# A decoder trunk of two layers: loops and branches of the layers and of the first pass over the experts written out as straight code

### What does this kernel compute?

```python
def _swiglu(h, w1, w3, w2):
    return (jax.nn.silu(h @ w1) * (h @ w3)) @ w2
...
    for e in range(N_EXPERTS):
        out = out + combine[:, e:e + 1] * _swiglu(tok, w1[e], w3[e], w2[e])
...
    for l in range(DEPTH):
        mod = (cond @ ada_w[l] + ada_b[l])[:, None, :]
        sh1, sc1, g1, sh2, sc2, g2 = jnp.split(mod, 6, axis=-1)
        lam_init = 0.8 - 0.6 * math.exp(-0.3 * l)
        h = _rmsnorm(x, norm1_g[l]) * (1.0 + sc1) + sh1
        x = x + g1 * _hybrid_mixer(h, positions, w_in[l], ...)
        h = _rmsnorm(x, norm2_g[l]) * (1.0 + sc2) + sh2
        if l % 2 == 0:
            f = _swiglu(h, ffn_w1[l // 2], ffn_w3[l // 2], ffn_w2[l // 2])
        else:
            f = _moe(h, router_w[l // 2], router_b[l // 2], moe_w1[l // 2], moe_w3[l // 2], moe_w2[l // 2])
        x = x + g2 * f
    return _rmsnorm(x, final_norm_g)
```

### Which lines change?

The loop over `l` becomes a loop of the program that writes the kernel, on all five engines, so each engine has both layers one behind the other, and branches on `l` become a choice at build time. The first pass over the experts is written out in the same way, four pairs one behind the other, on TensorE, ScalarE and VectorE; all their waits are for constants. The second pass keeps its loop over the pairs and stands, for these three engines, under one branch on the number of passes, which is read behind the first pass and no longer ahead of it. SyncE keeps its loop over the pairs' loads. No operation on data is added or taken away.

```diff
--- before.py
+++ after.py
+        def when(eng, holds):
+
+            def run(work):
+                if isinstance(holds, bool):
+                    if holds:
+                        work()
+                else:
+                    with eng.If(holds):
+                        work()
+            return run
...
         @block.sync
...
-            with sp.Fori(0, L) as l:
-
-                with sp.If(l > 0):
+            for l in range(L):
+
+                if l > 0:
                     sp.wait_ge(params_ready, 1)
...
         @block.tensor
...
-            with pe.Fori(0, L) as l:
+            for l in range(L):
...
-                with pe.If(l < 1):
+                if l < 1:
 
                     for g in range(FG + 1):
...
             pe.wait_ge(shift_ready, 1)
-            pe.wait_ge(npass_ready, 1)
-            npass = pe.value_load(npass_i[0:1, 0:1], min_val=1, max_val=2)
-            with pe.Fori(0, npass) as p:
+            def expert_pass(p):
...
-                with pe.Fori(0, PAIRS) as pair:
+                def one_pair(pair):
                     it = p * PAIRS + pair
...
-                            with pe.If(pair > 0):
+                            @when(pe, pair > 0)
+                            def _():
                                 scatter(it - 1, 2 * pair)
-                            with pe.If(pair < 1):
+                            @when(pe, pair < 1)
+                            def _():
                                 pe.wait_ge(selw_ready, p + 1)
                                 gather_few(EXPERTS - 1)
...
+                if p == 0:
+                    for pair in range(PAIRS):
+                        one_pair(pair)
+                else:
+                    with pe.Fori(0, PAIRS) as pair:
+                        one_pair(pair)
                 scatter(p * PAIRS + PAIRS - 1, 0)
+
+            expert_pass(0)
+            pe.wait_ge(npass_ready, 1)
+            npass = pe.value_load(npass_i[0:1, 0:1], min_val=1, max_val=2)
+            with pe.If(npass > 1):
+                expert_pass(1)
...
         @block.scalar
...
-            with act.Fori(0, L) as l:
+            for l in range(L):
...
         @block.vector
...
-            with dve.Fori(0, L) as l:
+            for l in range(L):
...
-                before_scaled = step_no[0]
-                with dve.If(l > 0):
+                if l > 0:
                     scaled_x()
-                step_no[0] = before_scaled
-                with dve.If(l < 1):
+                if l < 1:
...
             split(0, 1)
-            dve.wait_ge(npass_ready, 1)
-            npass = dve.value_load(npass_i[0:1, 0:1], min_val=1, max_val=2)
             dve.sem_clear(vec_order)
             step_no[0] = 0
-            with dve.Fori(0, npass) as p:
-                with dve.If(p > 0):
+            def expert_pass(p):
+                if p > 0:
...
         @block.gpsimd
...
-            with pool.Fori(0, L) as l:
+            for l in range(L):
```

More of the change, by code:

```diff
@@ L633, in _ @@
                                  a["diff_norm_g"][l].rearrange("(n p) -> n p", n=1)).then_inc(rows_loaded, 16)
-                with sp.If(l < 1):
+                if l < 1:
                     for i in range(8):
@@ L809, in unit @@
                             ada(acc, [(n, ada_first[:, n, :]) for n in FIRST_DVE])
-                        with pe.If(l > 0):
+                        if l > 0:
                             pe.wait_ge(ada_summed, ADA_HALVES)
@@ L1146, in turn_weights @@
                     ins.then_inc(selw_turned, 1)
-                with pe.If(p > 0):
+                if p > 0:
                     pe.wait_ge(sel_ready, p + 1)
@@ L1245, in _ @@
                         if g == EG - 1:
-                            with pe.If(pair < PAIRS - 1):
+                            @when(pe, pair < PAIRS - 1)
+                            def _():
                                 pe.wait_ge(e_gtl, it * G2 + G2 - 1 + BEGUN)
@@ L1437, in branch_out @@
                         act.copy(yh[:, n, :], y[:]).then_inc(y_high, 1)
-                with act.If(l < 1):
+                if l < 1:
                     act.wait_ge(params_ready, 1)
@@ L1556, in _, with one_pair @@
                         split(p * PAIRS, first)
-                with act.Fori(0, PAIRS) as pair:
+                def one_pair(pair):
                     it = p * PAIRS + pair
@@ L1595, in _ @@
                         else:
-                            with act.If(pair < PAIRS - 1):
+                            @when(act, pair < PAIRS - 1)
+                            def _():
                                 split(it + 1, j + 3 - NEU)
@@ L1603, in _ @@
                             if part == "b1" and g == 0:
-                                with act.If(pair < 1):
+                                @when(act, pair < 1)
+                                def _():
                                     high_of_few(it)
@@ L1629, in _ @@
                     keep_output(FEW)
+                if p == 0:
+                    for pair in range(PAIRS):
+                        one_pair(pair)
+                else:
+                    with act.Fori(0, PAIRS) as pair:
+                        one_pair(pair)
+            expert_pass(0)
+            act.wait_ge(npass_ready, 1)
+            npass = act.value_load(npass_i[0:1, 0:1], min_val=1, max_val=2)
+            with act.If(npass > 1):
+                expert_pass(1)
             A(rt[:, 98:99], C["eps"], ACT.Sqrt)
@@ L1972, in _ @@
                 step(dve.reciprocal(rstd[:], rstd[:]))
-                before_norm = step_no[0]
-                with dve.If(l > 0):
+                if l > 0:
                     normed(1, 24, 32, ROW["norm2"], False)
-                step_no[0] = before_norm
-                with dve.If(l < 1):
+                if l < 1:
                     normed(1, 24, 32, ROW["norm2"], True)
@@ L2129, in add_output, with one_pair @@
                         ins.then_inc(x_added, 1)
-                with dve.If(p > 0):
+                if p > 0:
                     split(p * PAIRS, 0)
                     split(p * PAIRS, 1)
-                with dve.Fori(0, PAIRS) as pair:
+                def one_pair(pair):
                     it = p * PAIRS + pair
@@ L2166, in _ @@
                         else:
-                            with dve.If(pair < PAIRS - 1):
+                            @when(dve, pair < PAIRS - 1)
+                            def _():
                                 split(it + 1, j + 2 - NEU)
@@ L2174, in _ @@
                                 if g == 0:
-                                    with dve.If(pair < 1):
+                                    @when(dve, pair < 1)
+                                    def _():
                                         low_of_few(it)
                             if part == "d0" and g == EG - 1:
-                                with dve.If(pair < PAIRS - 1):
+                                @when(dve, pair < PAIRS - 1)
+                                def _():
                                     low_of_big(it + 1)
@@ L2188, in _ @@
                                 if g == 0:
-                                    with dve.If(pair > 0):
+                                    @when(dve, pair > 0)
+                                    def _():
                                         add_output(it - 1)
@@ L2194, in _ @@
                     keep_output(FEW)
+                if p == 0:
+                    for pair in range(PAIRS):
+                        one_pair(pair)
+                else:
+                    with dve.Fori(0, PAIRS) as pair:
+                        one_pair(pair)
                 add_output(p * PAIRS + PAIRS - 1)
@@ L2197, in _ @@
                 step_no[0] = 0
+            expert_pass(0)
+            dve.wait_ge(npass_ready, 1)
+            npass = dve.value_load(npass_i[0:1, 0:1], min_val=1, max_val=2)
+            with dve.If(npass > 1):
+                expert_pass(1)
             dve.wait_ge(f_std, 1)
@@ L2264, in mixer_ada @@
                             load_ada(ada_place(i, half) + 2, l, l)
-                with pool.If(l > 0):
+                if l > 0:
                     pool.wait_ge(ada_summed, ADA_HALVES)
@@ L2278, in _ @@
                         pool.tensor_tensor(m, m, (part0, part1)[q % 2][:], ALU.add).then_inc(part_used, 1)
-                with pool.If(l < 1):
+                if l < 1:
                     pool.wait_ge(merged, 4)
```

### What did one profiled run look like?

How to read it: one execution, slowest core, us unless ns; L and a number is a source line. 1 busy time by engine, 2 the same in 40 slices (tenths; PEclk the granted TensorE clock), 3 DMA queues, 4 the chain that set the end, 5 groups by cost and what they waited for, 6 DMA issues and landing times.

```text
span 1886.4 us, 28894 instructions
## 1 busy us (share of the span) xinstructions
PE 1757.6 (93%) x10380; PEld 1532.4 (81%) x10380; DVE 1530.7 (81%) x1310; ACT 1149.3 (61%) x1153; POOL 502.4 (27%) x367
## 2 busy tenths in 40 slices
PE   7998999989997979998699999999999999999997
PEld 6978898889997879988687777877778877788775
DVE  6686885698845898857589997899879999889995
ACT  3363444344443644434378887788877888778874
POOL 0784880268703886822000000000000000000000
PEclk7798999989998989999799999999989999999998
DMA  9564463558745545542399999899999999999992
GB/s 319 161 196 139 161 209 122 170 167 269 255 155 165 190 158 181 184 161 91 111 393 397 398 397 382 333 397 398 397 354 346 397 397 397 374 343 397 397 397 115
DMA packets 256495, 517.29 MB, mean 274 GB/s; under 512 B 16004, under 2 KB 111054, under 8 KB 241998
## 3 DMA queue, kind: packets, MB, share of 16 engines
q1 hardware_dynamic: 244814, 473.22, 69.1%
q0 software_dynamic: 11520, 41.95, 6.3%
HBM read 514.09 MB, written 1.05 MB: 273 GB/s over the span
## 4 chain that ended last, share of the span: by engine, by line
PE 70%; DVE 12%; DMA 8%; issue 6%; ACT 3%; SPq 1%; DVEq 0%; ACTq 0%
PE ps L696 50%; DVE elo L2029 6%; DMA raw_more<-in_moe_w 6%; PE ps L688 3%; PE ps L689 3%; PE ps L953 2%; PE ps L1135 1%; DMA raw<-in_moe_w 1%; PE ps L982 1%; PE ps L766 1%; PE ps L756 1%; PE ps L1116 1%; PE ps L1108 1%; PE ps L786 1%; PE ps L1012 1%
## 5 line engine op out<-in xcount | busy, mean ns | idle before, releaser
L394 DVE TENSOR_TENSOR slo<-raw,shi 128x1024 fp32r<-128x1024 f32 (+2 forms) x210 | 378.6, 1842 | 85.6 <-ACT shi L385 84.5
L2029 DVE TENSOR_TENSOR elo<-raw_more,ehi 128x2048 fp32r<-128x2048 f32 x192 | 432.5, 2284 | 4.2 <-ACT ehi L1525 3.3
L1525 ACT CAST ehi<-raw_more 128x2048 fp32r<-128x2048 f32 x192 | 365.6, 1914 | 63.0 <-DMA raw_more<-in_moe_w 41.4
L696 PE MATMUL ps<-hh,shi 128*128 128x256 f32 x1280 | 371.0, 290 | 16.3 <-DVE hl L1701 15.7
L696 PE MATMUL ps<-hh,slo 128*128 128x256 f32 x1280 | 363.3, 284 | 0.0
L696 PE MATMUL ps<-hl,shi 128*128 128x256 f32 x1280 | 363.3, 284 | 0.0
L2029 DVE TENSOR_TENSOR elo<-raw,ehi 128x2048 fp32r<-128x2048 f32 x144 | 325.0, 2285 | 13.3 <-issue 5.9
L1525 ACT CAST ehi<-raw 128x2048 fp32r<-128x2048 f32 x144 | 273.4, 1908 | 57.0 <-DMA raw<-in_moe_w 30.4
L385 ACT CAST shi<-raw 128x1024 fp32r<-128x1024 f32 (+2 forms) x210 | 208.9, 1032 | 113.8 <-PE ps L696 98.2
L696 PEld LDWEIGHTS ps<-hh,shi 128*128 128x128 f32 x1280 | 247.8, 194 | 25.4 <-issue 22.1
L696 PEld LDWEIGHTS ps<-hl,shi 128*128 128x128 f32 x1280 | 248.1, 194 | 0.3
(11 more groups left out here) (327 smaller groups left out, 3073.8 us busy)
## 6 DMA issues: line engine op xcount, KB each, us to landing
raw_more<-in_moe_w SPq DMA_DIRECT2D x192, 1024.0 KB, 12.3
raw<-in_moe_w SPq DMA_DIRECT2D x144, 1024.0 KB, 12.4
raw<-in_w_in SPq DMA_DIRECT2D x50, 1024.0 KB, 5.2
ada_raw<-in_ada_w POOLq DMA_DIRECT2D x80, 512.0 KB, 4.2
raw<-in_ffn_w SPq DMA_DIRECT2D x33, 1024.0 KB, 5.3
raw<-in_w_branch SPq DMA_DIRECT2D x8, 1024.0 KB, 5.5
raw<-in_w_out SPq DMA_DIRECT2D x8, 1024.0 KB, 5.5
raw<-in_ada_w SPq DMA_DIRECT2D x4, 1024.0 KB, 10.3
```

The costliest lines, as they stand in the source:

```text
L394: dve.tensor_tensor(slo[:, u, 0:n], raw[:, slot, half * n:(half + 1) * n], shi[:, u, 0:n].bitcast(f32), ALU.subtract).then_inc(split_full[ ...
L696: ins = mm(outp, lhs, rhs, start=first and n == 0, stop=last and n == 2, skip_group_check=True)
L1525: act.copy(ehi[:, j % EHI, :], raw_at(j % ERAW)).then_inc(e_hi, 1)
L2029: TT(elo[:, j % ELO, :], raw_at(j % ERAW), ehi[:, j % EHI, :].bitcast(f32), ALU.subtract) \
```

### How fast was the old version?

| | |
|---|---|
| median of 3 runs | 1889.48 us (1886.63 to 1891.58) |
| the profiled execution | 1888.13 us, its span 1886.4 us |
| TensorE, matmuls | 1757.6 us busy, 93% of the span |
| VectorE | 1530.7 us busy, 81% |
| ScalarE | 1149.3 us busy, 61% |
| chain that ended last, by engine | TensorE 70%, VectorE 12%, DMA 8%, issue 6%, ScalarE 3% |
| read from memory | 514.09 MB, mean 273 GB/s |
| instruction queues | q8 1.61 MB, q14 0.52 MB |
| instructions | 28894 |

### What happened to the run time?

The edit saved 0.65% of the run time.

The kernel after the change takes 1871.37 us, against 1884.7 us for the kernel before, as medians of 12 runs each; the ratio is 0.9935 with a 95% interval of 0.9914 to 0.9957. That is faster by 12 us (8 to 16 us), a small gain of 0.65% but clear of the noise, where 37 us were forecast. A second round of runs gave 0.9929 (0.9899 to 0.9958). The profiled execution after took 1871.2 us, its span is 1869.4 us, 17 us less than the span before.

What follows compares the result with a forecast made beforehand. TensorE and the VectorE and ScalarE chains bound the layers; weight transfers and seams lie close in the experts. Terms of 13.5 + 2.8 + 5.4 + 15 = 37 us saved gave 1852 us, range 1830 to 1876.

Steps and rivals of the forecast that it cites:

- the seams of the pairs: Between expert pairs: 2.79 us of TensorE idling plus 1.7 us of low clock, 4.5 us at each of three seams, 13.5 us.
- the seam of the layers: Between the two layers: removing the jump back gives 2.75 us, counted as 2.8 us in the sum.
- the skip over the feed-forward code: In layer 1: removing the skip over its feed-forward code gives up to 5.4 us.
- register work and skips in the layers: In the layers: constants remove register work ahead of waits and skips, an estimated 15 us of the chain's 109 us issue.
- the transfers allow the whole gain: In the experts: transfers need 222 us per pair against 233.3 us between seams, so have 11 us to give back.
- longer straight code does no harm: In the expert stage: code loads starving engines while transfer engines are full would give 1905 us; chance of slower 0.03.

### Why was the prediction wrong: two of its four terms were far too large?

**The main cause.** The kernel got faster by 12 us, 0.65%, and most of that came because the jumps back between the pairs of experts are gone. The experts' half of the change alone, with both layers left in their loops, took 9.6 us off (ratio 0.9949, 0.9923 to 0.9976), and with two turns of two pairs, which keep all the register work of the waits and one of the three jumps, 8.5 us were off (0.9955, 0.9927 to 0.9983). The layers' half alone took 5.7 us off.

The forecast was 37 us, the sum of four terms: 13.5 us at the seams of the pairs, 2.8 us at the seam of the layers, up to 5.4 us for the skip over the feed-forward code, and 15 us of register work and skips in the layers. The last one failed most: by the measured gains some 2 to 4 us of it are there. The skip gave 1 us or less, the seams of the pairs about 10 us, and a table load that the forecast didn't have took about 2 us back. That the measured 1871 us lies in the forecast's range of 1830 to 1876 us is luck: the kernel before was itself measured 4.8 us faster beside it (1884.7 us) than in the median that the forecast started from (1889.48 us), and that median times the ratio is 1877 us.

How the jump acts: in the records of TensorE's queue, before the change, the branch that ends a pair is held for 6.2 to 6.3 us at each of the three seams:

```
start us, us, instruction of TensorE's queue, line
1165.32 0.04 ALU_OP L1154
1165.42 6.27 COMPARE_BRANCH L1154
1171.75 0.13 FUSED_REGOPS L1154
1172.00 0.04 FUSED_REGOPS L1166
```

The queue runs ahead of its engine, so the matmuls already issued go on till 1169.4 us, and 2.8 us are seen as idle. At the third seam it is 2.7 us. At the middle one it is nothing: the queue is held from 1399.9 us for 6.2 us, but the granted clock was already at its 1.2 GHz level, the matmuls already issued took till 1406.4 us, and TensorE's idle time ahead of the next is 0.1 us. From the chain and the windows of the kernel before:

```profile
1406.18 0.24 PE ps L689
1406.42 0.02 issue
```

```profile
1400.00:1410.00 10.00, 9.87 (x33) 7.60 (x34) 6.29 (x5) 8.31 (x7) 0.00 (x0) 0.74 0.90 313
```

The Trainium skill, "Runtime: NRT & Kernel Launch", section "Instruction fetch mechanics", says that instructions are fetched in sequence and that a taken branch out of the window at hand waits for a fetch of its target. The records agree in that only long jumps are held (6.2 us over a pair's code of 1,006 matmuls and as many weight loads), and the straight kernels have no such wait at the seams; that it is the fetch, and not something else in the jump, no run here shows. Nor do the runs tell TensorE's jump from those of VectorE and ScalarE, which went with it in every kernel: with two turns of two pairs it is VectorE's queue that stands last in the chain at the seam that is left (3.4 us).

What a seam costs is worked out from the starts of TensorE's matmuls: the time from 30 matmuls ahead of a pair's first one to 60 behind it, at the three seams, in the profile of each kernel. With it stand the layers (TensorE's first matmul to the first of the router's stage), the router's stage (from there to the 25th matmul of the pairs), and the pairs (from there to the last matmul).

| kernel | seams, us | sum | layers | router | pairs |
|---|---|---|---|---|---|
| before | 23.7, 23.7, 23.5 | 70.9 | 904.7 | 35.9 | 932.9 |
| layers straight alone | 24.9, 23.4, 23.6 | 72.0 | 900.0 | 38.9 | 934.1 |
| pairs in two turns | 19.3, 24.6, 21.9 | 65.8 | 895.6 | 37.0 | 929.3 |
| experts straight alone | 21.7, 19.3, 19.3 | 60.3 | 903.5 | 36.8 | 922.6 |
| the same in a loop of one turn | 19.3, 22.1, 19.3 | 60.7 | 907.3 | 35.7 | 920.8 |
| the whole change | 19.3, 21.9, 19.3 | 60.5 | 892.2 | 38.1 | 925.8 |
| the whole change, second profile | 19.3, 19.3, 22.1 | 60.6 | 893.6 | 38.0 | 926.0 |
| the whole, layers in a loop of one turn | 21.9, 19.3, 19.3 | 60.5 | 896.8 | 37.9 | 922.8 |

The two kernels with a loop of one turn have a constant for its counter in the program that ran, so what stands in that loop is straight code in them too.

**The seams of the pairs, forecast at 13.5 us (4.5 us each).** The mechanism was right for two of the three seams: an idle stretch at the jump back, and a low clock behind it. The forecast read the first seam and took the others to be like it, but the middle one has no idle stretch. It takes 23.7 us all the same, against 21.9 us for the middle seam of the kernel after, and its stretch at the 1.2 GHz level is 10.2 us long against 6.8 us. The size was somewhat off. With three straight seams they take 60.3 to 60.7 us in place of 70.9 and 72.0 us, so 10 to 11 us less. One of the three straight seams is 2.4 to 2.8 us longer than the other two in every one of the five kernels, and not always the same one: there the granted clock is still at its lower level for a while. So not each seam gets back its low clock. TensorE has an idle gap of some 1.3 us ahead of every seam of the kernel after, where it waits for VectorE's products (1.27, 1.25 and 1.25 us), and the clock fell behind the second of them alone. In the windows of the kernel after, around the second seam:

```profile
1372.00:1382.00 10.00, 8.75 (x43) 7.01 (x42) 9.32 (x7) 8.19 (x8) 0.00 (x0) 1.00 1.03 387
1382.00:1392.00 10.00, 10.00 (x49) 9.12 (x49) 3.81 (x4) 3.97 (x5) 0.00 (x0) 0.66 1.02 376
1392.00:1402.00 10.00, 10.00 (x44) 8.08 (x43) 9.94 (x7) 8.32 (x7) 0.00 (x0) 1.00 0.98 347
```

**The claim that the transfers allow the whole gain.** Nearly right. Of the 11 us by which the means of the seams differ, some 10 us are left over the whole of the pairs: 933.5 us as the mean of the two kernels with three jumps, 923.6 us as the mean of the five with none. About 1 us is given back, which is less than the spread of the five (920.8 to 926.0 us). A pair's transfers need 222 us at 397 GB/s, so an engine that comes early out of a seam has little to gain before it waits for tiles. ScalarE's waits for expert tiles did grow with the change:

```profile
ACT ehi L1552 <- DMA raw_more<-in_moe_w: 52.0, 80, 5.7
...
ACT ehi L1552 <- DMA raw<-in_moe_w: 35.7, 60, 0.8
```

against

```profile
ACT ehi L1525 <- DMA raw_more<-in_moe_w: 41.4, 73, 0.8
...
ACT ehi L1525 <- DMA raw<-in_moe_w: 30.4, 49, 1.1
```

before, 15.9 us more in all. Most of that can't be on the path, as the pairs' stage became shorter by 7 us between these two profiles.

**The seam of the layers, forecast at 2.8 us.** Right as a reading: TensorE's idle time ahead of the first matmul of layer 1 is 2.75 us before, 2.0 to 3.1 us in the other kernels that keep the layers in loops, and none in the four that don't. What it gave in time was not measured by itself.

**The skip over the feed-forward code, forecast at up to 5.4 us.** Wrong, and this could have been read beforehand. Before the router's first product in layer 1 the weight load stood for 5.4 us with no releaser named, and TensorE's queue did hold the branch for 5.6 us; but the matmul of the same product had a row of its own that put 5.0 us down to VectorE's normalised tokens. The jump ran beside a wait for data. With the layers straight the weight load's gap is 4.5 us in all four profiles, with loops 5.2 to 5.5 us. The term is worth 1 us or less.

**The register work and skips of the layers, forecast at 15 us.** This term failed most, and it is the greater part of the miss. It was an estimate, a share of the chain's 109 us of issue, and no row bore its size. The layers' half of the change alone takes away all register operations of the layers on TensorE, VectorE, ScalarE and GpSimd, with their jumps and skips too: 5.7 us in all (ratio 0.9970, 0.9945 to 0.9995), 10.4 us at the interval's far end, where the three terms on the layers summed to 23.2 us. Meanwhile that run's chain has 4.2% of issue in place of 5.8%, some 30 us less: the chain's pieces of issue got shorter by far more than the time did, and its shares of transfers (8 to 11%) and VectorE (12 to 14%) grew. How much of the 5.7 us is register work was not told apart. As an estimate from these figures: with 2.8 us for the seam and up to 1 us for the skip, about 2 us are left for it, or 4 us if the 2 us that the router's stage gave back (next) are added; at the interval's far end it would be 8 to 9 us, still well under 15.

**What the forecast had left out.** In the kernels with straight layers a table load of ScalarE came to stand on the router's chain, between the last copy of the tokens and the exponential of the router. From the timeline of ScalarE, after:

```profile
910.66 2.15 ACT L1563 COPY htok<-ps 128x512 f32<-128x512 f32 x4
912.83 1.28 ACT L1565 ACT_TABLE_LOAD   x1
914.12 0.20 ACT L1565 ACTIVATE rt<-rt 128x2 f32<-128x2 f32 x1
```

and before:

```profile
922.71 2.05 ACT L1536 COPY htok<-ps 128x512 f32<-128x512 f32 x4
924.66 0.21 ACT L1538 ACTIVATE rt<-rt 128x2 f32<-128x2 f32 x1
```

All four kernels with straight layers have it there, none of the four with loops does. The first matmul behind it comes 16.6 to 16.7 us after the start of the stage, instead of 15.1 to 15.3 us. ScalarE has nine table loads fewer in all (37 in place of 46), but one of them moved onto the path. The router's stage takes 37.9 to 38.9 us with straight layers and 35.7 to 37.0 us with loops: the means are 1.9 us apart, given back of what the layers gain (7.1 us between the means of 902.8 and 895.7 us). The difference, 5.2 us, is near the 5.7 us measured for the layers' half, but the layers' times of kernels with the same code lie up to 11.7 us apart, so this agreement may be chance. No kernel moved the table load alone.

**The second pass and the code's loads.** That longer straight code does no harm held: its queues moved 1.75 MB in place of 2.13 MB, and no new stall of a queue shows at a seam. What the change leaves is one jump over the code of the second pass, which holds TensorE's queue for 3.6 us near the end (1850.8 to 1854.4 us), and which the kernel before did not have there. TensorE works off what is queued meanwhile, and 0.45 us of issue are seen behind it.

### What carries over to other kernels?

Read what a jump costs at the place itself: look there for the idle time of the engine and the low clock behind it, and then at the row of the matmul as well as that of the weight load, since a jump that runs beside a wait for data gives nothing back. The chain's share of issue isn't a sum to be taken off; price only pieces at which neither the weight load nor the matmul has another releaser, and read every seam before one is multiplied. And where control flow is written out, look at where the automatic table loads of ScalarE come to stand, and weigh the gain against the transfer time of the stage.

### What did the runs show of the hardware that was not expected?

- A branch that jumps back over a pair's code holds TensorE's queue for 6.2 to 6.3 us, every time, in the kernels that keep it (before, layers straight alone, and the middle seam with two turns), and 3.7 to 4.8 us at the seam of the layers. The 2.8 us of idle time in the profile are what is left of it behind the work already queued, and at the middle seam before the change, where that work ran at the lower clock, nothing is left. The Trainium skill, "Advanced Engine Details and Errata", section "Control Flow Timing", gives about 108 ns for a compare-and-branch; the records have 0.03 to 0.09 us for the most of them (128 of 146 before the change), 0.17 to 0.43 us for some of TensorE's, and the long jumps are the exception.
- In layers that run from the same code the time from TensorE's first matmul to the router's stage ranges from 895.6 to 907.3 us between four profiles, with TensorE's idle time at 66.6 to 73.1 us. The time without that idle time lies up to 18 us apart, and the granted clock stood at its lower level for 106 to 130 us of the layers in these profiles. The same is seen between kernels. The first product of layer 1 (31 us from its start) ran at a mean granted clock of 0.94 before the change and 0.71 after it, as the windows show:

```profile
589.00:620.00 31.00, 30.94 (x247) 30.50 (x247) 21.02 (x19) 13.27 (x21) 24.00 (x17) 0.94 0.54 172
```

```profile
574.00:605.00 31.00, 31.00 (x195) 31.00 (x196) 15.72 (x16) 9.61 (x15) 24.12 (x19) 0.71 0.53 171
```

  So 52 matmuls fewer were done in the same time. In the second profile of the whole change the same stretch ran at 0.95, as before the change: one pair of profiles can't price a gain of a few us in these layers.
